# Expert tokens normalised inside the memory attention, the sample tile second, and the sample's high and low parts paired in the output phase

## The diff under test

Five things are done.

1. In the attention, `a_scaled` (the scaling of tile n) stands behind the statistics of tile t on DVE, where both exist.
2. The memory attention takes the tiles in the order `ORD` = 0, 8, 1, ..., 7. Steps carry a fourth index c = i - 4: the tile whose expert tokens are made. PE transposes `xnc` of c at the head of a step and `xn` behind the queries; `xT` has one buffer. ACT, POOL and DVE do the square, the root, the scaling, the gain, high and low part in between. The last two tiles (c = 7, 8) follow in the last step, the very last inside the first hidden block (its groups wait for the tiles that they need). `xnc` and `xf` lie over `wmk`. The first two expert blocks are loaded behind the second tile's store, and split in the last step.
3. The weights and caches of the memory attention are loaded in the order queries, sample keys, output, sample values, all behind the last add of the attention.
4. In the output phase high and low part of all tokens lie in one array, ordered: high of 0 to 1087, low of the sample, low of the prompt. So high and low of the sample are 128 neighbouring columns and one stationary operand; the two 64-row halves of the sum are added at the end by two products with `stack` (two identities one above the other). The sample's groups come first in a quad (`O_ORDER`), its output fifth (`Y_ORDER`). DVE makes the low part in two pieces.
5. `TURN` = 136: expert blocks 0 to 3 are loaded with hidden blocks 136 to 139.

The diff, cut to its core:

```diff
-TURN = NB - QUAD
+TURN = GATE1 + 3
...
-    xnc = sb("xnc", [128, 2, D])
-    xf = sb("xf", [128, 2, DC, 128])
+    xf = wmk[:, 0:2, :].rearrange("p a (b t) -> p (a b) t", t=128)
+    xnc = wmk[:, 2:4, :].rearrange("p a b -> p (a b)")
...
+    O_ORDER = [NT] + list(range(NT))
+    Y_ORDER = [0, 1, 2, 3, NT, 4, 5, 6, 7]
...
+    def a_scaled(e, n):
+        np_ = width(n)
+        e.wait_ge(sem("a_rstd"), n + 1)
+        need(e, "a_tx", n)
+        nc.vector.tensor_scalar(xn[0:np_, :], at(xres, n)[0:np_, :], rst[0:np_, 0:1], None, ALU.mult).then_inc(sem("a_xn"), 1)
...
-            e.wait_ge(sem("a_rstd"), n + 1)
-            need(e, "a_tx", n)
-            nc.vector.tensor_scalar(xn[0:np_, :], at(xres, n)[0:np_, :], rst[0:np_, 0:1], None, ALU.mult).then_inc(sem("a_xn"), 1)
+        if n is not None and t is None:
+            a_scaled(e, n)
...
+        if n is not None and t is not None:
+            a_scaled(e, n)
...
+    ORD = [0, NT] + list(range(1, NT))
...
+        return [(real(i - 2), real(i - 1), real(i), real(i - 4)) for i in range(NT + 3)]
...
+        if c is not None:
+            x_transposes(e, c, 0)
...
+        if x is not None:
+            e.wait_ge(sem("b_xn"), x + 1)
+            need(e, "b_xT", x * 2)
+            if c is not None:
+                e.wait_ge(sem("c_xf"), c + 1)
+            pe_transposes(xn, banks(0, 2), width(ORD[x]), "b_tx")
+            if x == 0:
+                m_keys(e, 1)
...
+        if t == NT:
+            x_transposes(e, NT - 1, 0)
...
+    def x_transposes(e, c, bank):
+        e.wait_ge(sem("c_xn"), c + 1)
+        need(e, "c_xf", c)
+        if c == NT:
+            e.wait_ge(sem("b_xmid"), (NT + 1) * 2)
+        else:
+            e.wait_ge(sem("b_xT"), min(c + 4, NT + 1) * 2)
+        pe_transposes(xnc, banks(bank, 2), width(ORD[c]), "c_tx")
...
+    def x_square_of(e, c):
+        p = width(ORD[c])
+        e.wait_ge(sem("b_xmid"), (c + 1) * 2)
+        need(e, "c_rstd", c)
+        e.drain()
+        nc.scalar.activation(sq[0:p, :], xres[0:p, ORD[c], :], ACT.Square, accum_out=ssq[0:p, 8:9]).then_inc(sem("c_xssq"), 1)
...
+    def b_act(e, t, q, x, c):
+        if t is not None and t >= 1:
+            x_square_of(e, t - 1)
+        if t == NT:
+            split_high(e, 0)
+            split_high(e, 1)
+        if c is not None:
...
+        if t == NT:
+            x_high(e, NT - 1)
+            x_square_of(e, NT)
+            x_high(e, NT)
...
+    def b_dve(e, ch, t, q, x, c):
+        if c is not None:
+            x_gained(e, c, 0)
...
+        if c is not None:
+            x_low(e, c)
+        if t is not None and t >= 1:
+            x_scaled(e, t - 1)
...
+            if known(g, 0):
+                if k == 0:
+                    e.wait_ge(sem("c_xf"), NT)
+                if k == 1:
+                    x_transposes(e, NT, 6)
+                e.wait_ge(sem("xl_ready"), max(ORD.index(t) for t in range(o // 128, (o + w + 127) // 128)) + 1)
...
-            parts = [(a[par][:, b, cols(t)], v_[par][:, b, h * 512:(h + 1) * 512])
-                     for b in range(QUAD) for a, v_ in ((wh, vh), (wl, vh), (wh, vl))]
-            mm_sum(ps[0:width(t), k % O_BANKS, :], parts, "output")
+            c = slice(h * 512, (h + 1) * 512)
+            if t == NT:
+                parts = [(wboth(par, b)[:, SEQ:SEQ + 2 * SAMPLE], v_[par][:, b, c]) for b in range(QUAD) for v_ in (vh, vl)]
+            else:
+                low = T + SAMPLE + t * 128
+                parts = [(wboth(par, b)[:, o:o + 128], v_[par][:, b, c])
+                         for b in range(QUAD) for o, v_ in ((t * 128, vh), (low, vh), (t * 128, vl))]
+            mm_sum(ps[:, k % O_BANKS, :], parts, "output")
+            if known(qd, NQUAD - 1) and k == 9:
+                sample_summed(e)
...
+    def sample_summed(e):
+
+        e.wait_ge(sem("added"), (NQUAD - 1) * OGRP + 2)
+        e.wait_ge(sem("stacked"), 1)
+        for h in range(2):
+            i = nc.tensor.matmul(ps[0:SAMPLE, 6 + h, :], stack[:, :], acc[:, slot(NT), h * 512:(h + 1) * 512], start=True, stop=True)
+        i.then_inc(sem("s_sum"), 1)
...
+        nc.vector.tensor_tensor(w[:, T:T + SAMPLE], act_in[:, b % 2, SEQ:T], w[:, SEQ:T].bitcast(F32), ALU.subtract)
+        nc.vector.tensor_tensor(w[:, T + SAMPLE:2 * T], act_in[:, b % 2, 0:SEQ], w[:, 0:SEQ].bitcast(F32), ALU.subtract).then_inc(sem("w_lo"), 1)
...
+        e.wait_ge(sem("u_lo"), NB)
+        nc.vector.memset(acc[SAMPLE:128, slot(NT), :], 0.0)
+        nc.vector.tensor_tensor(stack[:, :], ident[:, 0:SAMPLE], ident[:, SAMPLE:128], ALU.add).then_inc(sem("stacked"), 1)
+        e.wait_ge(sem("stacked"), 1)
...
+        for k in range(2):
+            summed(e, NQUAD - 1, k)
+        for i, t in enumerate(Y_ORDER):
+            if t == NT:
+                e.wait_ge(sem("s_sum"), 1)
+                for h in range(2):
+                    nc.vector.tensor_copy(acc[0:SAMPLE, slot(NT), h * 512:(h + 1) * 512], ps[0:SAMPLE, 6 + h, :]).then_inc(sem("s_whole"), 1)
+            else:
...
-            load(wmq[:], w_mq, "b_q_in")
-            load(wmo[:], w_mo, "b_o_in")
             sp.wait_ge(sem("m_xn"), 2)
-            load(mkTc_s[:], mkTc, "b_cache_in")
-            load(mvc_s[:], mvc, "b_cache_in")
+            load(wmq[:], w_mq, "w_in_2")
+            load(mkTc_s[:], mkTc, "s_k_in")
+            load(wmo[:], w_mo, "w_out_in")
+            load(mvc_s[:], mvc, "s_in")
...
+            for i, t in enumerate(ORD):
+                sp.wait_ge(sem("b_xmid"), (i + 1) * 2)
+                load(x3_d[t * 128:t * 128 + width(t), :], xres[0:width(t), t, :], "x3_out")
+                if t == NT:
+                    sp.wait_ge(sem("b_pv"), i + 1)
+                    block_in(0)
...
-                if g >= TURN:
+                if TURN <= g < TURN + QUAD:
                     expert_in(g - TURN)
...
```

More of the change, by code:

```diff
@@ L840, in m_gained, with b_pe @@
             gained(xT, banks(6, 2), 3, 128, k * 4, 4).then_inc(sem("m_xT"), 1)
+    ORD = [0, NT] + list(range(1, NT))
     def b_steps():
         real = lambda i: i if 0 <= i <= NT else None
[L844 to L856, removed]
+        return [(real(i - 2), real(i - 1), real(i), real(i - 4)) for i in range(NT + 3)]
+    def b_pe(e, t, q, x, c):
+        if c is not None:
+            x_transposes(e, c, 0)
         if t is not None:
-            p = width(t)
+            p = width(ORD[t])
             e.wait_ge(sem("b_p"), t + 1)
@@ L982, in b_dve @@
                 e.wait_ge(sem("m_mm"), 4)
-            need(e, "b_qmm", x - 1)
+            need(e, "b_qmm", x)
             for k in range(2):
-                gained(b_xT(x), banks(0, 2), 2, width(x), k * 4, 4).then_inc(sem("b_xT"), 1)
+                gained(xT, banks(0, 2), 2, width(ORD[x]), k * 4, 4).then_inc(sem("b_xT"), 1)
             b_scaled(e, x + 1)
@@ L990, in b_dve @@
         if q is not None:
-            pq = width(q)
+            pq = width(ORD[q])
             e.wait_ge(sem("b_s"), q + 1)
@@ L1008, in cols @@
+        if t == NT:
+            x_scaled(e, NT)
+            x_gained(e, NT, 6)
+            x_low(e, NT)
     def cols(t):
         return slice(t * 128, t * 128 + width(t))
-    def x_act(e):
-        for n in range(NT + 1):
-            p = width(n)
-            need(e, "c_rstd", n)
-            nc.scalar.activation(sq[0:p, :], xres[0:p, n, :], ACT.Square, accum_out=ssq[0:p, 0:1]).then_inc(sem("c_xssq"), 1)
-            if n >= 1:
-                x_high(e, n - 1)
-        x_high(e, NT)
-    def x_high(e, n):
-        e.wait_ge(sem("c_xf"), n + 1)
-        nc.scalar.activation(xh[:, :, cols(n)], xf[:, n % 2, :, 0:width(n)], ACT.Copy).then_inc(sem("xh_ready"), 1)
@@ L1055, in x_pe @@
-    def x_pe(e):
-        for n in range(NT + 1):
-            e.wait_ge(sem("c_xn"), n + 1)
-            need(e, "c_xf", n - 1)
-            pe_transposes(xnc[:, n % 2, :], banks(2 * (n % 2), 2), width(n), "c_tx")
     def h_bank(g, k):
@@ L1242, in h_pool @@
     def h_pool(e):
-        for g in range(NB):
+        for g in range(2, NB):
             split_low(e, g)
@@ L1473, in _ @@
             pool.wait_ge(sem("m_xn"), 2)
-            for m in range(NT + 1):
-                b_pool(pool, ch, m)
-            x_pool(pool, ch)
+            b_pool(pool, ch, 0)
+            b_pool(pool, ch, 1)
+            for t, q, x, c in b_steps():
+                if t is not None and t >= 1:
+                    x_pool(pool, ch, t - 1)
+                if x is not None and x + 2 <= NT:
+                    b_pool(pool, ch, x + 2)
+            pool.wait_ge(sem("b_qmm"), NT + 1)
+            split_low(pool, 0)
+            x_pool(pool, ch, NT)
+            split_low(pool, 1)
             h_pool(pool)
@@ L1607, in _ @@
             load(mem_v.rearrange("(m p) c -> p m c", p=128), mkv[:, :, 1, :], "mem_out")
-            for t in range(NT + 1):
-                sp.wait_ge(sem("b_xmid"), (t + 1) * 2)
-                load(x3_d[t * 128:t * 128 + width(t), :], xres[0:width(t), t, :], "x3_out")
```

(2 more changed lines are left out.)

247 lines of the change are left out of this document (128 added, 119 removed).

## The computation

```
h = h + MemoryCrossAttn(rms(h), mem)      # 4 heads of 128 over 256 memory tokens; the sample has its own cached keys
h = h + PEER(rms(h))                      # 16384 single-neuron experts, 8 heads, the best 16 of each
y = rms_final(h)

PEER, for token t:  q = x Wq;  scores against 8 x 2 x 128 keys;  top 16 of each half, top 16 of the sums
                    out = sum over picked experts e of  gate(e) * gelu(u_e . x) * v_e
```

## Where the time went without the edit

| | |
|---|---|
| median of 3 runs | 4341.63 us (4340.21 to 4343.39) |
| the profiled execution's own time | 4340.36 us |
| its span, first to last instruction | 4338.5 us |
| mean granted clock of PE in the span | 0.978 |
| PE busy | 4226.2 us (97%) |
| DVE busy | 2383.5 us (55%) |
| ACT busy | 1285.2 us (30%) |
| POOL busy | 407.4 us (9%) |
| matmuls of the hidden blocks, L1079 | 3 x 3456 |
| matmuls of the output phase, L317 | 3 x 2304 |

### Profiler output for the unedited kernel

One profiled execution on the slowest core, in us unless ns is written; L12 is line 12 of the kernel. 1 busy time (PEld: TensorE's weight loads), 2 busy tenths in 40 slices (PEclk: granted clock), 3 DMA queues, 4 the chain that ended last, 5 costly groups with the idle time before them and its releaser, 6 DMA issues.

```text
span 4338.5 us, 56678 instructions
## 1 busy us (share of the span) xinstructions
PE 4226.2 (97%) x22358; PEld 3671.9 (85%) x22358; DVE 2383.5 (55%) x4464; ACT 1285.2 (30%) x2696; POOL 407.4 (9%) x260
## 2 busy tenths in 40 slices
PE   8999899699999999999999999899999999999999
PEld 5666568599999999999999999788878888788877
DVE  2333132211999875888888880455555555555554
ACT  2222111211222225666666662211111111111111
POOL 0000000111222221111111111000000000000000
PEclk9999799699999999999999999999999999999999
DMA  5000130111222222333444433855545545455552
GB/s 187 0 0 0 57 141 20 39 37 35 91 91 91 91 91 97 147 151 150 157 157 157 157 153 129 230 135 130 135 133 136 136 131 135 128 135 136 136 136 72
DMA packets 386588, 484.81 MB, mean 112 GB/s; under 512 B 290720, under 2 KB 308648, under 8 KB 383208
## 3 DMA queue, kind: packets, MB, share of 16 engines
q1 hardware_dynamic: 383976, 411.43, 31.6%
q10 hardware_dynamic: 2448, 71.30, 3.8%
HBM read 329.78 MB, written 153.89 MB: 111 GB/s over the span
## 4 chain that ended last, share of the span: by engine, by line
PE 96%; DMA 1%; DVE 1%; ACT 1%; issue 0%; POOL 0%; DVEq 0%; SPq 0%; ACTq 0%; POOLq 0%
PE ps L317 47%; PE ps L1079 40%; PE ps L1117 3%; PE ps L1095 1%; PE ps L886 1%; DMA xres<-x 1%; PE ps L906 1%; PE ps L311 0%; PE ps L398 0%; PE ps L891 0%; PE ps L450 0%; PE ps L916 0%; PE ps L448 0%; DVE xf L1047 0%; DMA toeplitz_rows<-PT 0%
## 5 line engine op out<-in xcount | busy, mean ns | idle before, releaser
L1079 PE MATMUL ps<-xh,uh 128*128 128x364 f32 (+1 forms) x3456 | 1138.3, 329 | 8.0 <-POOL ul L1240 7.2
L1079 PE MATMUL ps<-xl,uh 128*128 128x364 f32 (+1 forms) x3456 | 1137.5, 329 | 0.0
L1079 PE MATMUL ps<-xh,ul 128*128 128x364 f32 (+1 forms) x3456 | 1136.4, 329 | 0.0
L317 PE MATMUL ps<-vh,wh 128*128 128x512 f32 (+1 forms) x2304 | 898.6, 390 | 14.0 <-DVE wl L1415 14.0
L317 PE MATMUL ps<-vh,wl 128*128 128x512 f32 (+1 forms) x2304 | 898.4, 390 | 0.0
L317 PE MATMUL ps<-vl,wh 128*128 128x512 f32 (+1 forms) x2304 | 897.3, 389 | 0.0
L1425 DVE TENSOR_TENSOR acc<-acc,ps 128x512 f32<-128x512 f32 (+1 forms) x576 | 394.2, 685 | 709.9 <-PE ps L317 709.9
L1079 PEld LDWEIGHTS ps<-xh,uh 128*128 128x128 f32 x3456 | 651.4, 188 | 11.2 <-issue 10.1
L1079 PEld LDWEIGHTS ps<-xl,uh 128*128 128x128 f32 x3456 | 651.1, 188 | 0.0
L1079 PEld LDWEIGHTS ps<-xh,ul 128*128 128x128 f32 x3456 | 650.4, 188 | 0.0
L317 PEld LDWEIGHTS ps<-vh,wh 128*128 128x128 f32 (+1 forms) x2304 | 419.3, 182 | 119.3 <-issue 14.3
(11 more groups left out here) (217 smaller groups left out, 3727.7 us busy)
## 6 DMA issues: line engine op xcount, KB each, us to landing
hidden_after_gelu<-hid SPq DMA_DIRECT2D x128, 544.0 KB, 3.0
gates<-gs ACTq DMA_DIRECT2D x17, 4096.0 KB, 11.3
act_in<-hidden_after_gelu SPq DMA_DIRECT2D x128, 544.0 KB, 5.8
gate_in<-gates SPq DMA_DIRECT2D x128, 544.0 KB, 7.3
ur<-u_t SPq DMA_DIRECT2D x128, 512.0 KB, 4.4
vr<-v_w SPq DMA_DIRECT2D x128, 512.0 KB, 3.5
ur<-wq SPq DMA_DIRECT2D x16, 512.0 KB, 4.1
win<-w_in SPq DMA_DIRECT2D x2, 2048.0 KB, 12.3
```

The source lines that it names most:

```text
L317: i = nc.tensor.matmul(out, lhsT, rhs, start=(k == 0), stop=(k == len(pairs) - 1))
L1079: i = nc.tensor.matmul(ps[:, h_bank(like, k), 0:w], lhsT, rhs, start=(m == 0), stop=(m == len(parts) - 1))
```

## Forecast, written ahead of the run

TensorE (PE), 96% of the chain, bounds the kernel. From 4340.36 us, -12.4 - 42.5 - 0.7 - 57.2 = -112.8 gives 4227.6, as a median 4229; likeliest case 4220 to 4238 (0.62), whole range 4209 to 4250.

## Measured

New time over old: 0.9751, so faster.

| | before | after |
|---|---|---|
| median of the runs | 4342.51 us (4 runs, 4340.21 to 4347.73) | 4235.26 us (4 runs, 4234.39 to 4237.44) |
| ratio | | 0.9751 [0.9739, 0.9763] |
| profiled execution, its span | 4340.36, 4338.5 us | 4237.44, 4235.5 us |
| mean granted clock | 0.978 | 0.981 |

The change takes 107 us off the median.

The account below looks back on a forecast made before the run.

Parts of the forecast that it names:

- Part B: Memory attention: expert tokens made inside its steps, sample second; hidden phase at 804.2 instead of 846.70, -42.5 us, bounds -60 and -20.
- Step 2: Memory attention, sample queries and scores: 44.0 us, with queries 7.15, tile transposes 0.87, values 1.8, scores 22.10, output 7.54.
- The rival of a fallen clock: Clock falls to 0.50 in the seven mixed steps, doubling their 133 us of PE work: 4362 us, chance 0.01.
- the mixed steps: Memory attention steps that also make expert tokens: regular 19.47 us plus 0.87 of added transposes, 20.34 each, 101.7 for five.
- Step 10: Last step of the memory attention: PE idles 3.8 us for ACT's `PTb`, values take 1.8; 15.3 us in all.
- Part A: Attention, scaling moved behind the softmax statistics: waits for `yT` go, -10.5, first step -1.9; -12.4 us, bounds -13 and 0.
- Part C: Output phase, pairing of the sample's high and low parts: 256 fewer matmuls, -58.1, +0.9 added; -57.2 us, quads of 47.2.
- The sum of the halves: End of the output phase: two f32 products, once, 0.43 us each, adding 0.9 us.
- the fourth rival: Output phase: paired groups pay for their weight loads, 54 ns x 256 = 13.8 us; 4243 us, chance 0.04.
- Part D: Output phase start, four experts loaded earlier: wait becomes a 12.6 us stall in quad 0, excess 16.1; -0.7 us, bounds -5 and +4.5.
- The first rival: No stall in the output phase's first quad, expert 4's data there by 2755: 15.5 us less, 4213 us, chance 0.12.
- The other rivals: DVE and ACT bind the mixed steps, 4249, 0.12; sample products keep full clock, 4211, 0.07; pairing brings nothing, 4287, 0.02.

Follow-up runs that it names:

- the one with the tidied end: Kernel after, with ACT copying `PTb` first in the memory attention's last step and POOL's two `split_low` waiting for DVE's scalings: 4228.28 us, ratio 0.9741 to the kernel before.

## Looking back

### Why the prediction was right, point by point

The measured 4235.26 is 6 us above the forecast of 4229 and inside the likeliest case's own range (4220 to 4238). In the two profiled executions the miss is 9.9 us (112.8 forecast, 102.9 measured): the one of before ran 2.2 us under its median and the one of after 2.2 above, so the medians make it look smaller. The mechanisms were the forecast's; one step of it failed, by 11.8 us, and part of that was hidden by terms that came out better than forecast for reasons that it had not named. That is luck.

**Part B, the step that failed: "Step 2 ... queries 7.15, tile transposes 0.87, values 1.8".** These were priced at the full clock, from a regular step, while the clock fell in the 5.4 us that PE waits ahead of them and the 64-column queries did not bring it back: 13.55, 1.71, 3.04. That is 8.5 of the 11.8 us; the rest is the sample scores, 24.39 for 22.10, and the output, 8.54 for 7.54. The run with idle products, on marks that make the step 56.6, gives 11.1 of it back. The wait was in sight: the earlier trace rows have the first queries end at 575.56 (567.68 + 7.88) and PE's next softmax transposes at 583.27, with the first scores between. What the prediction did not ask is what stands behind that wait once the sample is second. The rival of a fallen clock was put in the wrong place, the mixed steps; these ran at 1.00, 20.34 us each, to the hundredth.

**Part B, the rest.** Step 10's values waited for `PTb` as forecast and then took 3.52 instead of 1.8, at a granted clock of 0.57: the same loss behind a wait as in step 2, and 16.8 for 15.3. Behind it stood a contention that no row of before was read for: 1.8 us of PE's wait for `x_scaled(8)`. DVE took 2.85 us beside POOL's 2.37. The Trainium skill (SBUF — State Buffer, section "SBUF: two separate sides") says that VectorE, in a mode that uses two ports or with two operands in SBUF, shares a pair of ports with GpSimd, and that one operation holds the pair to its end while the other waits. This trace agrees: from POOL's start to DVE's end are 2.92 us (807.07 to 809.99), about POOL's 2.37 and DVE's own 0.74 one after the other; which mode the scaling used no run here shows. Against these two losses, hidden blocks 0 and 1, that had begun at a low clock in the kernel before (0.50 in its first 4 us; 26.75 for the 144 matmuls in the earlier trace rows), now take 24.0 at the rate of their last 120 (19.96): 2.8 us that the forecast had not counted.

**Part A** measured 10.75 at the first tile's transposes, 11.0 by undoing it, for 12.4. The waits for `yT` are gone as forecast, and up to the first products of the memory keys the gain was 12.67 (513.16 to 500.49). The rest went behind that, in rows of before and then of after:

```profile
513.16 16.32 PE ps L317 x32
...
531.63 1.09 PE ps L311 x8
...
560.97 0.87 PE ps L311 x8
```

```profile
500.49 16.61 PE ps L327 x32
...
519.25 1.84 PE ps L321 x8
```

Behind a wait of 1.5 us that both kernels have, the eight transposes take 1.09 us in the kernel before and 1.84 in the changed one, at a granted clock of 0.76 (518 to 525 us; 1.00 from 531 to 537 us in the kernel before), and with what follows 1.9 us are lost. Ten of the twelve traces of changed kernels have this loss, the one with part A undone among them; the run with the idle products alone and the one with the tidied end don't. So it isn't part A's; of the kernel before there is one trace only, so whether the change makes it likelier stays open. In the first step the gain was 1.45, not 1.9: the first statistics begin at 48.90 instead of 50.35, and what holds them now is the load of `w_in` that lands at 34.64 and the projection behind it, which the prediction did not name as next in line.

**Part C** was right in its size: quads of 47.16 for 47.2, 0.228 us for each matmul saved by undoing it, for 0.227. The sum of the halves was mis-sized, 1.86 for 0.86: the two products at L1425 stand in the trace as four instructions, as the other plain f32 products do. The prediction's 6.87 / 16 divided by instructions; the code has 8 products there, 0.86 each, and two of them would have been 1.7. The load of 128 columns stayed hidden, so the 13.8 us of the fourth rival did not come; by the unpaired run narrow and wide groups cost the same per matmul. The Trainium skill's rule on weight loads (TensorE: Matmul & The Clock Gate, section "LDWEIGHTS (loading the stationary operand)") fits as far as 128 columns take longer than 64, 188 against 134 ns, though not twice as long; it changes nothing in the time here.

**Part D** was right in mechanism: PE ran 14.8 us on six banks, then waited 11.1 (forecast 12.6) for the first add behind expert 4, whose gates landed at 2724.44, then ran a few us at a clock of 0.53. Excess 14.9 for 16.1. The first rival, no stall, was a kernel two experts away: loading them early gave the 15.4 us that its sum named (15.5).

The other rivals fell: DVE and ACT did not bind the mixed steps, the sample's scores stayed at 0.50 nearly to their end (592 to 613 us), and the pairing did bring its 58 us.

### What to carry to other kernels

When work is put into another order, look at what comes behind each wait of PE that stays: a wait costs its length, and what follows it may pay again, at the lower clock. In this kernel idle products in the wait repaired that where the useful work at hand, eight transposes, was too small to do it; what they cost elsewhere has to be counted too, here some 5 us with 22 of them. When loads are moved ahead so that a phase starts at once, follow the queue to the first item that was not moved: here the stall waited there, and two more items were worth 15 us.

### What the runs showed of the hardware that was not expected

- 64 matmul instructions of 64 columns (32 f32 products), back to back with PE busy in every us, ran at a granted clock of 0.50 from start to end (13.55 us); the same number of 128 columns behind the same wait passed to 1.00 on the way (9.12 us); at 1.00 the narrow ones take 7.09.
- A DVE scaling of 128 x 1024 f32, 0.74 us alone, takes 2.85 beside a POOL subtraction of that size; moved, the POOL operation slowed the next scaling as much.
- 22 idle products, 5 us long, brought a wait of about 3 us some 780 us later, at the first jump back of a loop; six with about as many columns (3072 for 2816) did not. Its cause is open.
